# Where a decoder layer's expert gates are multiplied in, and which queue loads what that needs

## Chip, cores, metric

The kernel runs on one core of one Trainium2 chip. The metric is the device time in microseconds, the median of several executions.

## The reference

One layer of a decoder trunk for 576 tokens (512 of a prompt, 64 of samples) and 2048 channels. The change lies in its expert part (PEER): every token picks 16 of 16384 single-neuron experts in each of 8 heads.

```python
def _peer(h, w_query, sub_keys, u_tab, v_tab):
    ...
    eidx = jnp.take_along_axis(cidx, best_j, axis=-1)
    gate = jax.nn.softmax(best_s, axis=-1)
    ...
        u = u_tab[ib]
        a = jnp.einsum('bd,bhkd->bhk', hb, u).astype(jnp.float32)
        a = jax.nn.gelu(a, approximate=False) * gb
        return jnp.einsum('bhk,bhkd->bd', a.astype(v_tab.dtype), v_tab[ib])
```

## The kernel before

The expert part is computed densely. In the chunk phase TensorE multiplies all tokens by `peer_u`, in 128 chunks of 128 experts: each weight block of 128x1024 is loaded by SyncE's queue, rounded by ScalarE to a high part and split by GpSimd or VectorE into a low part, and a chunk takes two blocks, three products each. ScalarE applies Gelu into one of two staging buffers `gsp`, and GpSimd stores it to DRAM (`act_scr`). Meanwhile VectorE and TensorE build the gates of 384 of the tokens (TD) densely in DRAM (`gate_scr`), which ends at chunk 72. From then on groups of four chunks are fused: SyncE's queue loads the activations and the gates of a group, VectorE multiplies, ScalarE's queue stores the product back over the activations. In the value phase (16 rounds of 16 steps) TensorE multiplies the 384 tokens' products by `peer_v`, read back group by group as `gl`; VectorE adds up the results. The other 192 tokens' experts are gathered one by one: GpSimd picks the activations (`a_el`) and the rows of `peer_v` by indirect DMA, and VectorE accumulates 192 rows (`axpy`, "row products"), 12 to a round.

Of the kernel before, what the change touches and what calls it, by code (L numbers as in the profile page):

```python
# [92 lines left out]
FUSE_AT = [max(UA + UG + 3 + round(1.25 * g), GRP * g + 6) for g in range(NG - 1)]  # L93
# [74 lines left out]
def build(nc, d, o):  # L168
    ctx = ExitStack()
    with ctx:  # L170
# [107 lines left out]
        (fu_a, fu_g), e = run(rM + 2 * SGRP * TD * 4, ("fu_a", [P, 2, GRP, TD], F32), ("fu_g", [P, ND, GRP, GT], F32))  # L278
# [41 lines left out]
        def ring_b(t):  # L320
# [10 lines left out]
            oah oab m_done sc_mm sc_f ft_x ft_e ft_g tr_g trf_g oh g_mm g_ev fgl0 fgl1 fuz fst0 fst1 ahi a_rdy pas asp0 asp1 gl0 gl1  # L331
# [9 lines left out]
        def _(sp):  # L341
# [14 lines left out]
            def load(b):  # L356

                sp.wait_ge(s_lo, b - 1)
                sp.dma_start(raw[:, b % 2].rearrange("p m c -> p (m c)"), d["w"][b]).then_inc(s_raw[b % 2], 16)

            def fuse_inputs(g):

                u = g % 2
                if g >= 2:
                    sp.wait_ge(S[f"fst{u}"], 16 * (g // 2))
                if g:
                    sp.wait_ge(S["fuz"], GRP * g)
                for q in range(2):
                    sp.wait_ge(S[f"asp{q}"], 16 * (2 * g + 2))
                sp.dma_start(fu_a[:, u], d["asp"][GRP * g:GRP * (g + 1), :, 0:TD].rearrange("c p t -> p c t")  # L370
                             ).then_inc(S[f"fgl{u}"], 16)
                sp.dma_start(fu_g[:].rearrange("p b i t -> p b (i t)"),
                             d["g_scr"][0:ND, :, GRP * g:GRP * (g + 1)].rearrange("b j i t -> j b (i t)")
                             ).then_inc(S[f"fgl{u}"], 16)

# [7 lines left out]
            loads(2, B_U + 2 * FUSE_AT[0])  # L383

            for t in range(FUSE_AT[0], NCHUNK):
                for q in range(2):
                    load(B_U + 2 * t + q)
                if t == FUSE_AT[0]:
                    sp.wait_ge(S["g_ev"], 8 * ND + 2)
                    for u in range(2):  # L390
                        sp.wait_ge(S[f"gput{u}"], 16 * ((ND + 1 - u) // 2))
                if t in FUSE_AT:
                    fuse_inputs(FUSE_AT.index(t))
                if t == FUSE_AT[4] + 1:
                    for g in range(2):
                        sp.wait_ge(S[f"fst{g}"], 16)
                        gated_inputs(g, g)
# [8 lines left out]
            fuse_inputs(NG - 1)  # L406

            def values(s, loops=(), more=True):

                bl = [(r, 16 * n) for r, n in loops]  # L410
                for i in range(16):
                    if more and i in (2, 6):

                        u = i // 4
                        sp.wait_ge(S["a_rdy"], at_step(SGRP * s + GRP * (u + 1), [(r, SGRP * n) for r, n in loops]))
                        sp.wait_ge(S[f"fst{u}"], 16 * (NS - u) if loops else 16 * (s + 2))
                        gated_inputs(2 * s + 2 + u, u, loops)
                    b = 16 * s + i + 4
                    if more or i < 12:
                        sp.wait_ge(S["v_lo"], at_step(b - 3, bl))  # L420
                        value_load(b, loops)

            values(0)
            with sp.Fori(0, NS - 3) as i:
                values(1, [(i, 1)])
            values(NS - 2)
# [21 lines left out]
        def _(pool):  # L448
# [135 lines left out]
            def put(t, loops=(), per=1, more=True):  # L584

                bl, tl = [(r, 4 * per) for r in loops], [(r, 2 * per) for r in loops]
                if more:
                    split(B_U + 2 * t + 2, bl)
                    split(B_U + 2 * t + 3, bl)
                pool.wait_ge(s_free_b, at_step(N_SPILL + t + 1, tl))  # L590
                pool.dma_start(d["asp"][at_step(t, tl)], gsp[:, t % 2]).then_inc(S[f"asp{t % 2}"], 16)  # L591
# [16 lines left out]
            puts(UA + UG, NCHUNK - 2 - UA - UG)  # L608
            put(NCHUNK - 2)
            put(NCHUNK - 1, more=False)  # L610
# [27 lines left out]
            for u in range(2):  # L638
                pool.wait_ge(S[f"fst{u}"], 16 * NS)
# [25 lines left out]
        def _(act):  # L665
# [291 lines left out]

            def fused_out(g):

                act.wait_ge(S["fuz"], GRP * (g + 1))  # L960
                act.dma_start(d["asp"][GRP * g:GRP * (g + 1), :, 0:TD].rearrange("c p t -> p c t"), fu_a[:, g % 2]
                              ).then_inc(S[f"fst{g % 2}"], 16)
# [20 lines left out]
            for t in range(UA + UG, NCHUNK - 1):  # L983
                plain(t)
                if t - UA - UG < len(late):
                    relay(*late[t - UA - UG])
                if t - 1 in FUSE_AT:
                    fused_out(FUSE_AT.index(t - 1))
                if t >= NCHUNK - 5:
                    for c in range(2 * (t - NCHUNK + 5), 2 * (t - NCHUNK + 5) + 2):  # L990
                        high(c)
# [5 lines left out]
            fused_out(NG - 2)  # L997

            def values(s, loops=(), more=True):

                for i in range(16):
                    if more or i < 13:
                        value_high(16 * s + i + 3, loops)
                    if more and i >= 14:
                        for k in range(GRP):
                            high(SGRP * (s + 1) + GRP * (i - 14) + k, loops, True)
                    if s == 0 and not loops and i == 2:
                        fused_out(NG - 1)
# [59 lines left out]
        def _(dve):  # L1068
# [627 lines left out]
            def fused(g):  # L1696

                u = g % 2
                dve.wait_ge(S[f"fgl{u}"], 32 * (g // 2 + 1))
                for k in range(GRP):  # L1700
                    both = fu_a[:, u, k].rearrange("p (b t) -> p b t", b=ND)
                    v.tensor_tensor(both, both, fu_g[:, :, k], ALU.mult).then_inc(S["fuz"], 1)  # L1702

# [13 lines left out]
            def picked(g, loops=()):  # L1717

                dve.wait_ge(S[f"el{g % 2}"], at_step(16 * GR_X * (g // 2 + 1), loops, 16 * GR_X))
                c = bass.ds(at_step(GR_X * g, [(r, 2 * GR_X * n) for r, n in loops]), GR_X)  # L1720
                s = bass.ds(at_step(g, [(r, 2 * n) for r, n in loops]), 1)
                v.tensor_tensor(a_sel[:, c], a_el[:, c], g_sel[:, s].rearrange("p a b -> p (a b)"), ALU.mult
                                ).then_inc(S["a_sel"], 1)
                dve.wait_ge(S["a_sel"], at_step(g + 1, [(r, 2 * n) for r, n in loops]))

            def axpy(n, loops=()):

                i = n % GR_X
                dve.wait_ge(S[f"row{i}"], at_step(16 * (n // GR_X + 1), [(r, 2 * c) for r, c in loops], 16))
                kl = [(r, 2 * GR_X * c) for r, c in loops]  # L1730
                dve.wait_ge(S["axpy"], at_step(n + 2, kl))
                dst = acc if i < 4 else acc_x
                v.scalar_tensor_tensor(dst[:], row_buf(i), a_sel[:, bass.ds(at_step(n, kl), 1)], dst[:], ALU.mult,  # L1733
                                       ALU.add).then_inc(S["axpy"], 1)

            turns = (1, 2, 3, 4, 5, 6, 8, 9, 10, 11, 12, 13)

            def values(s, loops=(), more=True):

                bl = [(r, 16 * n) for r, n in loops]  # L1740
                tl = [(r, 8 * n) for r, n in loops]
                for i in range(16):
                    j = i // 2
                    if i % 2:
                        for m in range(2):
                            if m == 0:
                                dve.wait_ge(S["vt"], at_step(8 * s + j + 1, tl))
                            else:
                                dve.wait_ge(S["v_used"], at_step(16 * s + i + 1, bl))
                            xt = x[:, 2 * j + m, 0:TD]  # L1750
                            v.tensor_tensor(xt, xt, PS[:, (2 * j + m) % 8, 0:TD], ALU.add).then_inc(S["v_free"], 1)
                    if more and i >= 14:
                        for k in range(GRP):
                            low(SGRP * (s + 1) + GRP * (i - 14) + k, loops)
                    if more or i < 13:
                        value_low(16 * s + i + 3, loops)
                    if i in (0, 7):
                        picked(2 * s + i // 7, loops)
                    if s == 0 and not loops and i == 1:
                        fused(NG - 1)  # L1760
                    if i in turns:
                        axpy(2 * GR_X * s + turns.index(i), loops)
                    if not more and i == 13:
                        for q in range(2):
                            hi_lo(p_raw[:, q], p_hi[:, q], p_lo[:, q]).then_inc(S["p_done"], 1)
                    if not more and i >= 14:
                        split(B_PG + i - 14)

            for g in range(NG - 1):
                fused(g)  # L1770
            for c in range(SGRP):
                low(c)
            for b in range(3):
                value_low(b)
            values(0)
            dve.wait_ge(S["p"], 16)
            with dve.Fori(0, NS - 2) as i:
                values(1, [(i, 1)])
            values(NS - 1, more=False)
# [740 lines left out]
```

## Time and profile before

| | |
|---|---|
| time, median of 3 runs | 4815.26 us (4814.06 to 4817.86) |
| the profiled execution's own time | 4819.95 us |
| its span | 4818.3 us |
| TensorE busy | 4695.0 us (97%) |
| VectorE / ScalarE / GpSimd busy | 2625.6 (54%) / 1241.5 (26%) / 1359.5 us (28%) |
| mean granted clock of TensorE | 0.986 |
| moved by DMA | 960.13 MB, mean 199 GB/s |
| queues: ScalarE and SyncE / GpSimd | q1 30.2%, q10 11.3% / q0 16.5% of 16 engines' span |

The span is cut into events of five engines. A row of a group of instructions says how often it ran, how long all and one of them took, and how long its engine idled just before them, and for whom. "PEclk" is the share of the full clock that TensorE was granted. The two stages of the change lie between some 2690 us (chunk 72) and around 3455 us (the last chunk's end), and from there to the end of the value phase.

### The profile page before, as it was taken

The page shows a single profiled execution, that of the slowest core. Times are in us where ns is not written, and L with a number is a line of the kernel's source. Part 1 is how long each engine was busy: PE and PEld are TensorE (multiplying, and loading weights), DVE is VectorE, ACT ScalarE, POOL GpSimd, SP SyncE. Part 2 cuts the span into 40 slices and gives each one's busy share as a digit, 9 for nine tenths or more (in the row PEclk, how much of TensorE's full clock was granted, in tenths as well). Part 3 has the DMA queues.
Part 4 walks back from the last instruction along what each step waited for, and adds up shares of the span by engine and source line. Part 5 has one row for each costly group of instructions (what it writes and reads, how often), then busy time and mean ns, then how long its engine had stood idle before and what let it go on. Part 6 is the DMA issues. An engine that isn't in the chain of part 4 may idle for free.

```text
span 4818.3 us, 83540 instructions
## 1 busy us (share of the span) xinstructions
PE 4695.0 (97%) x33225; PEld 4625.1 (96%) x33225; DVE 2625.6 (54%) x4734; ACT 1241.5 (26%) x1633; POOL 1359.5 (28%) x959
## 2 busy tenths in 40 slices
PE   8999999999999999999999989999899999999997
PEld 8999999989999999999999989999899999999997
DVE  6644442334326799366666111110188888888844
ACT  4113332133222122211111111112222333323332
POOL 1000000010000034434343333334374444544310
PEclk9999999999999999999999999999999999999999
DMA  6553345545544443354555676754698988989522
GB/s 210 164 169 105 125 150 168 157 158 171 188 123 137 151 135 118 109 171 170 177 182 170 218 245 226 232 184 149 217 356 333 344 332 333 352 335 344 193 79 92
DMA packets 541119, 960.13 MB, mean 199 GB/s; under 512 B 36608, under 2 KB 397072, under 8 KB 514704
## 3 DMA queue, kind: packets, MB, share of 16 engines
q1 hardware_dynamic: 196928, 489.22, 30.2%
q0 software_dynamic: 56816, 309.56, 16.5%
q10 hardware_dynamic: 287232, 159.42, 11.3%
q8 instruction: 94, 1.54, 0.1%
q14 instruction: 49, 0.40, 0.0%
HBM read 850.71 MB, written 243.53 MB: 227 GB/s over the span
## 4 chain that ended last, share of the span: by engine, by line
PE 67%; issue 20%; POOL 7%; DVE 3%; DMA 2%; ACT 1%; ACTq 0%; POOLq 0%; SPq 0%; DVEq 0%
PE PS L1870 42%; PE PS L2346 22%; POOL w_lo L581 6%; POOL act_scr L591 1%; DMA act_scr<-fu_a 1%; DMA w_raw<-in_w 1%; DVE w_lo L1075 0%; PE PS L1978 0%; ACTq L706 0%; PE PS L2004 0%; PE PS L2262 0%; ACT w_hi L671 0%; DVE h_lo L1099 0%; PE PS L1992 0%; DVE ss L1105 0%
## 5 line engine op out<-in xcount | busy, mean ns | idle before, releaser
L1870 PE MATMUL PS<-h_hi,w_hi 128*128 128x288 f32 x7808 | 2337.4, 299 | 67.7 <-POOL w_lo L581 45.4
L1870 PE MATMUL PS<-h_lo,w_hi 128*128 128x288 f32 x7808 | 2314.4, 296 | 0.0
L1870 PE MATMUL PS<-h_hi,w_lo 128*128 128x288 f32 x7808 | 2314.3, 296 | 0.0
L1870 PEld LDWEIGHTS PS<-h_hi,w_hi 128*128 128x128 f32 x7808 | 1478.8, 189 | 100.5 <-POOL w_lo L581 48.0
L1870 PEld LDWEIGHTS PS<-h_lo,w_hi 128*128 128x128 f32 x7808 | 1479.8, 190 | 0.6
L1870 PEld LDWEIGHTS PS<-h_hi,w_lo 128*128 128x128 f32 x7808 | 1479.8, 190 | 0.0
L671 ACT ACTIVATE w_hi<-w_raw 128x1024 fp32r<-128x1024 f32 x522 | 553.2, 1060 | 2487.4 <-PE PS L1870 2321.9
L581 POOL TENSOR_TENSOR w_lo<-w_raw,w_hi 128x1024 fp32r<-128x1024 f32 x254 | 623.8, 2457 | 1476.5 <-ACT w_hi L671 1476.5
L1075 DVE TENSOR_TENSOR w_lo<-w_raw,w_hi 128x1024 fp32r<-128x1024 f32 x270 | 333.9, 1237 | 509.3 <-ACT w_hi L671 505.5
L1702 DVE TENSOR_TENSOR fu_a<-fu_a,fu_g 128x384 f32<-128x384 f32 x128 | 89.5, 760 | 673.0 <-DMA fu_g<-gate_scr 673.0
L623 POOL DMA_INDIRECT rows<-v_rows,row_i x160 | 215.5, 1347 | 409.9 <-DVE acc L1733 357.9
L1733 DVE SCALAR_TENSOR_TENSOR acc<-rows,a_sel,acc 128x2048 f32<-128x2048 f32 x128 | 300.5, 2348 | 17.1 <-POOL acc_x L640 17.1
L615 POOL DMA_INDIRECT a_el<-act_scr,act_i x192 | 281.4, 1466 | 61.7 <-issue 58.2
L2346 PE MATMUL PS<-a_hi,w_hi 128*128 128x384 f32 x1024 | 261.8, 336 | 20.9 <-DVE w_lo L1715 20.9
L2346 PE MATMUL PS<-a_lo,w_hi 128*128 128x384 f32 x1024 | 261.0, 335 | 0.0
L2346 PE MATMUL PS<-a_hi,w_lo 128*128 128x384 f32 x1024 | 260.7, 335 | 0.0
L2346 PE MATMUL PS<-a_hi,v_hi 128*128 128x384 f32 x1024 | 259.8, 334 | 0.0
L2346 PE MATMUL PS<-a_lo,v_hi 128*128 128x384 f32 x1024 | 259.7, 334 | 0.0
L2346 PE MATMUL PS<-a_hi,v_lo 128*128 128x384 f32 x1024 | 259.7, 334 | 0.0
L1650 DVE TENSOR_REDUCE g_st<-PS 128x512 f32<-128x1024 f32 x96 | 117.7, 1227 | 233.4 <-PE PS L2318 232.1
L981 ACT ACTIVATE w_hi<-w_raw 128x1024 fp32r<-128x1024 f32 x128 | 136.1, 1063 | 385.6 <-PE PS L2346 350.0
L981 ACT ACTIVATE v_hi<-v_raw 128x1024 fp32r<-128x1024 f32 x128 | 135.6, 1059 | 303.9 <-PE PS L2346 272.5
(314 smaller groups left out, 5106.8 us busy)
## 6 DMA issues: line engine op xcount, KB each, us to landing
w_raw<-in_w SPq DMA_DIRECT2D x652, 512.0 KB, 4.0
v_rows<-in_w ACTq DMA_DIRECT2D x512, 256.0 KB, 3.7
v_raw<-in_w SPq DMA_DIRECT2D x128, 512.0 KB, 6.8
act_scr<-gsp POOLq DMA_DIRECT2D x128, 288.0 KB, 4.0
gate_scr<-g_st POOLq DMA_DIRECT2D x12, 2048.0 KB, 8.7
fu_a<-act_scr SPq DMA_DIRECT2D x32, 768.0 KB, 6.2
fu_g<-gate_scr SPq DMA_DIRECT2D x32, 768.0 KB, 8.4
act_scr<-fu_a ACTq DMA_DIRECT2D x32, 768.0 KB, 3.6
```

The lines of the kernel that those rows point to most:

```text
L581: nc.gpsimd.tensor_tensor(wlo[:, b % 2], raw[:, b % 2], whi[:, b % 2].bitcast(F32), ALU.subtract).then_inc(s_lo, 1)
L591: pool.dma_start(d["asp"][at_step(t, tl)], gsp[:, t % 2]).then_inc(S[f"asp{t % 2}"], 16)
L615: pool.indirect_dma_start(a_el[:, n:n + 1], None, act_flat, bass.IndirectOffsetOnAxis(ap=act_i[:, n // GR_X, n % GR_X].unsqueeze(1), axis= ...
L623: pool.indirect_dma_start(row_buf(n % GR_X), None, v_rows, bass.IndirectOffsetOnAxis(ap=row_i[:, n // GR_X, n % GR_X].unsqueeze(1), axis=0 ...
L671: nc.scalar.activation(whi[:, b % 2], raw[:, b % 2], ACT.Copy).then_inc(s_hi, 1)
L981: nc.scalar.activation(v_slot(b)[1], v_slot(b)[0], ACT.Copy).then_inc(S["v_hi"], 1)
L1075: v.tensor_tensor(wlo[:, b % 2], raw[:, b % 2], whi[:, b % 2].bitcast(F32), ALU.subtract).then_inc(s_lo, 1)
L1650: v.tensor_reduce(g_st[:, u, :, 4 * n:4 * n + 4].rearrange("p i q -> p q i"), both, axis=AX.X, op=ALU.add).then_inc(S["g_ev"], 1)
L1702: v.tensor_tensor(both, both, fu_g[:, :, k], ALU.mult).then_inc(S["fuz"], 1)
L1733: v.scalar_tensor_tensor(dst[:], row_buf(i), a_sel[:, bass.ds(at_step(n, kl), 1)], dst[:], ALU.mult, ALU.add).then_inc(S["axpy"], 1)
L1870: ins = mm(dst[:, a], w[:, m, at + n], xx[:, k, a * TH:(a + 1) * TH], start=first and n == 0 and r == 0, stop=last and n == len(ks) - 1 an ...
L2346: ins = mm(PS[:, (2 * j + m) % 8, 0:TD], w[:, m, k % GRP], xx[:, k], start=k + r == 0, stop=k == SGRP - 1 and r == 2)
```

## The change

The first 19 groups of four chunks (76 chunks) are fused as before, but one every 2.7 chunks instead of 1.25, with one buffer `fu_a` instead of two, and their loads are issued from ScalarE's queue. For the last 52 chunks VectorE multiplies the gates into the staging buffer `gsp`, before GpSimd stores it; the gates are loaded by ScalarE's queue four chunks at a time. SyncE's queue issues weights, and the first two `gl` loads eight blocks before the end of the phase. In the value phase VectorE's work is written out for all 16 rounds in place of a loop, and its row products are spread otherwise: 7 in round 0, from step 7 on, 13 in rounds 1 to 5, 12 in the others.

```diff
-FUSE_AT = [max(UA + UG + 3 + round(1.25 * g), GRP * g + 6) for g in range(NG - 1)]
+G_PUT = (UA + UG) // GRP + 1
+T_PUT = GRP * G_PUT
+FUSE_AT = [T_PUT - 2 + round(2.7 * g) for g in range(G_PUT)]
+GATES_AT = [T_PUT - 3] + [GRP * g - 3 for g in range(G_PUT + 1, NG)]
...
-        (fu_a, fu_g), e = run(rM + 2 * SGRP * TD * 4, ("fu_a", [P, 2, GRP, TD], F32), ("fu_g", [P, ND, GRP, GT], F32))
+        (fu_a, fu_g, gates), e = run(rM + (2 * SGRP - 1) * TD * 4, ("fu_a", [P, GRP, TD], F32),
+                                     ("fu_g", [P, ND, GRP, GT], F32), ("gates", [P, 2, ND, GRP, GT], F32))
...
-            def load(b):
-
-                sp.wait_ge(s_lo, b - 1)
-                sp.dma_start(raw[:, b % 2].rearrange("p m c -> p (m c)"), d["w"][b]).then_inc(s_raw[b % 2], 16)
-
-            def fuse_inputs(g):
-
-                u = g % 2
-                if g >= 2:
-                    sp.wait_ge(S[f"fst{u}"], 16 * (g // 2))
-                if g:
-                    sp.wait_ge(S["fuz"], GRP * g)
-                for q in range(2):
-                    sp.wait_ge(S[f"asp{q}"], 16 * (2 * g + 2))
-                sp.dma_start(fu_a[:, u], d["asp"][GRP * g:GRP * (g + 1), :, 0:TD].rearrange("c p t -> p c t")
-                             ).then_inc(S[f"fgl{u}"], 16)
-                sp.dma_start(fu_g[:].rearrange("p b i t -> p b (i t)"),
-                             d["g_scr"][0:ND, :, GRP * g:GRP * (g + 1)].rearrange("b j i t -> j b (i t)")
-                             ).then_inc(S[f"fgl{u}"], 16)
...
-            loads(2, B_U + 2 * FUSE_AT[0])
-
-            for t in range(FUSE_AT[0], NCHUNK):
-                for q in range(2):
-                    load(B_U + 2 * t + q)
-                if t == FUSE_AT[0]:
-                    sp.wait_ge(S["g_ev"], 8 * ND + 2)
-                    for u in range(2):
-                        sp.wait_ge(S[f"gput{u}"], 16 * ((ND + 1 - u) // 2))
-                if t in FUSE_AT:
-                    fuse_inputs(FUSE_AT.index(t))
-                if t == FUSE_AT[4] + 1:
-                    for g in range(2):
-                        sp.wait_ge(S[f"fst{g}"], 16)
-                        gated_inputs(g, g)
+            loads(2, B_PG - 8)
+
+            sp.wait_ge(S["fst"], 16 * 2)
+            for g in range(2):
+                gated_inputs(g, g)
+            loads(B_PG - 8, B_PG)
...
-            fuse_inputs(NG - 1)
+            sp.wait_ge(S["fst"], 16 * G_PUT)
+            for u in range(2):
+                sp.wait_ge(S[f"asp{u}"], 16 * (PRE // 2))
...
-                        sp.wait_ge(S[f"fst{u}"], 16 * (NS - u) if loops else 16 * (s + 2))
...
-            values(0)
-            with sp.Fori(0, NS - 3) as i:
-                values(1, [(i, 1)])
-            values(NS - 2)
+            with sp.Fori(0, NS - 1) as i:
+                values(0, [(i, 1)])
             values(NS - 1, more=False)
...
-            def put(t, loops=(), per=1, more=True):
+            def put(t, loops=(), per=1, more=True, gated=False):
 
                 bl, tl = [(r, 4 * per) for r in loops], [(r, 2 * per) for r in loops]
                 if more:
                     split(B_U + 2 * t + 2, bl)
                     split(B_U + 2 * t + 3, bl)
-                pool.wait_ge(s_free_b, at_step(N_SPILL + t + 1, tl))
+                if gated:
+                    pool.wait_ge(S["fuc"], at_step(t - T_PUT + 1, tl))
+                else:
+                    pool.wait_ge(s_free_b, at_step(N_SPILL + t + 1, tl))
                 pool.dma_start(d["asp"][at_step(t, tl)], gsp[:, t % 2]).then_inc(S[f"asp{t % 2}"], 16)
 
...
-            puts(UA + UG, NCHUNK - 2 - UA - UG)
-            put(NCHUNK - 2)
-            put(NCHUNK - 1, more=False)
+            puts(UA + UG, T_PUT - UA - UG)
+            with pool.Fori(0, (NCHUNK - 2 - T_PUT) // 2) as i:
+                for u in range(2):
+                    put(T_PUT + u, [i], gated=True)
+            put(NCHUNK - 2, gated=True)
+            put(NCHUNK - 1, more=False, gated=True)
...
-            for u in range(2):
-                pool.wait_ge(S[f"fst{u}"], 16 * NS)
+            pool.wait_ge(S["fst"], 16 * G_PUT)
+            pool.wait_ge(S["fuc"], NCHUNK - GRP - T_PUT)
             nc.gpsimd.memset(acc_x[:], 0.0).then_inc(S["axpy"], 1)
...
+            def gates_in(g):
+
+                u = g % 2
+                if g == G_PUT:
+                    act.wait_ge(S["g_ev"], 8 * ND + 2)
+                    for q in range(2):
+                        act.wait_ge(S[f"gput{q}"], 16 * (ND // 2))
+                if g >= G_PUT + 2:
+                    act.wait_ge(S["fuc"], GRP * (g - 1 - G_PUT))
+                act.dma_start(gates[:, u].rearrange("p b i t -> p b (i t)"),
+                              d["g_scr"][0:ND, :, GRP * g:GRP * (g + 1)].rearrange("b j i t -> j b (i t)")
+                              ).then_inc(S[f"fgc{u}"], 16)
+
+            def fused_in(g):
+
+                if g:
+                    act.wait_ge(S["fst"], 16 * g)
+                for q in range(2):
+                    act.wait_ge(S[f"asp{q}"], 16 * (2 * g + 2))
+                act.dma_start(fu_a[:], d["asp"][GRP * g:GRP * (g + 1), :, 0:TD].rearrange("c p t -> p c t")
+                              ).then_inc(S["fgl"], 16)
+                act.dma_start(fu_g[:].rearrange("p b i t -> p b (i t)"),
+                              d["g_scr"][0:ND, :, GRP * g:GRP * (g + 1)].rearrange("b j i t -> j b (i t)")
+                              ).then_inc(S["fgl"], 16)
+
             def fused_out(g):
 
                 act.wait_ge(S["fuz"], GRP * (g + 1))
-                act.dma_start(d["asp"][GRP * g:GRP * (g + 1), :, 0:TD].rearrange("c p t -> p c t"), fu_a[:, g % 2]
-                              ).then_inc(S[f"fst{g % 2}"], 16)
+                act.dma_start(d["asp"][GRP * g:GRP * (g + 1), :, 0:TD].rearrange("c p t -> p c t"), fu_a[:]
+                              ).then_inc(S["fst"], 16)
...
                 if t - 1 in FUSE_AT:
                     fused_out(FUSE_AT.index(t - 1))
+                if t in GATES_AT:
+                    gates_in(G_PUT + GATES_AT.index(t))
+                if t in FUSE_AT:
+                    fused_in(FUSE_AT.index(t))
...
-            fused_out(NG - 2)
...
-                    if s == 0 and not loops and i == 2:
-                        fused_out(NG - 1)
...
             def fused(g):
 
-                u = g % 2
-                dve.wait_ge(S[f"fgl{u}"], 32 * (g // 2 + 1))
+                dve.wait_ge(S["fgl"], 32 * (g + 1))
                 for k in range(GRP):
-                    both = fu_a[:, u, k].rearrange("p (b t) -> p b t", b=ND)
+                    both = fu_a[:, k].rearrange("p (b t) -> p b t", b=ND)
                     v.tensor_tensor(both, both, fu_g[:, :, k], ALU.mult).then_inc(S["fuz"], 1)
+
+            def gated(t):
+
+                g, k = t // GRP, t % GRP
+                if k == 0:
+                    dve.wait_ge(S[f"fgc{g % 2}"], 16 * ((g - G_PUT) // 2 + 1))
+                dve.wait_ge(s_free_b, N_SPILL + t + 1)
+                both = gsp[:, t % 2, 0:TD].rearrange("p (b t) -> p b t", b=ND)
+                v.tensor_tensor(both, both, gates[:, g % 2, :, k], ALU.mult).then_inc(S["fuc"], 1)
 
             def low(c, loops=()):
...
-            turns = (1, 2, 3, 4, 5, 6, 8, 9, 10, 11, 12, 13)
+            turns = [(s, i) for s in range(NS)
+                     for i in ((7, 8, 9, 10, 11, 12, 13) if s == 0 else
+                               (1, 2, 3, 4, 5, 6, 7, 8, 9, 10, 11, 12, 13) if s < 6 else
+                               (1, 2, 3, 4, 5, 6, 8, 9, 10, 11, 12, 13))]
+            assert len(turns) == NK_G
...
-                    if i in (0, 7):
-                        picked(2 * s + i // 7, loops)
-                    if s == 0 and not loops and i == 1:
-                        fused(NG - 1)
-                    if i in turns:
-                        axpy(2 * GR_X * s + turns.index(i), loops)
-                    if not more and i == 13:
+                            low(SGRP * (s + 1) + GRP * (i - 14) + k)
+                    if not last or i < 13:
+                        value_low(16 * s + i + 3)
+                    if (s, i) in turns:
+                        n = turns.index((s, i))
+                        if n % GR_X == 0:
+                            picked(n // GR_X)
+                        axpy(n)
+                    if last and i == 13:
...
-            for g in range(NG - 1):
-                fused(g)
-            for c in range(SGRP):
-                low(c)
-            for b in range(3):
+            for t in range(T_PUT - 1, NCHUNK):
+                if t - 1 in FUSE_AT:
+                    fused(FUSE_AT.index(t - 1))
+                if t == NCHUNK - 1:
+                    dve.wait_ge(S["fst"], 16 * G_PUT)
+                    for c in range(SGRP):
+                        low(c)
+                    value_low(0)
+                if t >= T_PUT:
+                    gated(t)
+            for b in range(1, 3):
                 value_low(b)
-            values(0)
-            dve.wait_ge(S["p"], 16)
-            with dve.Fori(0, NS - 2) as i:
-                values(1, [(i, 1)])
-            values(NS - 1, more=False)
+            for s in range(NS):
+                values(s)
             dve.wait_ge(S["v_free"], NVT)
 
             def gathered(q):
```

## Rows read from the trace of the kernel before

**Rows 1.** The page's costliest groups of instructions: a weight product and the fused product.

```profile
L1870 PE MATMUL PS<-h_hi,w_hi 128*128 128x288 f32 x7808 | 2337.4, 299 | 67.7 <-POOL w_lo L581 45.4
...
L1702 DVE TENSOR_TENSOR fu_a<-fu_a,fu_g 128x384 f32<-128x384 f32 x128 | 89.5, 760 | 673.0 <-DMA fu_g<-gate_scr 673.0
```

**Rows 2.** Windows: stretch, length, then busy us (instructions) of each engine.

```profile
core 0: us, PE busy (x) PEld busy (x) DVE busy (x) ACT busy (x) POOL busy (x), PEclk, DMA share, GB/s
2700.00:3200.00 500.00, 454.57 (x3270) 452.02 (x3269) 66.64 (x104) 90.36 (x102) 179.22 (x102) 0.94 0.72 232
3200.00:3400.00 200.00, 200.00 (x1511) 200.00 (x1511) 16.70 (x16) 42.55 (x48) 83.12 (x48) 1.00 0.48 154
...
3475.00:3500.00 25.00, 6.98 (x25) 6.69 (x26) 7.89 (x11) 3.17 (x3) 6.66 (x7) 0.64 0.80 321
3600.00:4200.00 600.00, 600.00 (x3463) 600.00 (x3463) 519.45 (x487) 182.95 (x216) 294.15 (x217) 1.00 0.89 339
```

**Rows 3.** The chain of waits, 2800 to 3900 us: start, duration, what.

```profile
3012.30 3.54 DMA act_scr<-fu_a
...
3479.10 15.01 DMA act_scr<-fu_a
```

More of the change, by code:

```diff
@@ L330, in build @@
             tabf tabr tabn smalls ck0 ck1 cv0 cv1
-            oah oab m_done sc_mm sc_f ft_x ft_e ft_g tr_g trf_g oh g_mm g_ev fgl0 fgl1 fuz fst0 fst1 ahi a_rdy pas asp0 asp1 gl0 gl1
+            oah oab m_done sc_mm sc_f ft_x ft_e ft_g tr_g trf_g oh g_mm g_ev fgl fgc0 fgc1 fuz fuc fst ahi a_rdy pas asp0 asp1 gl0 gl1
             v_raw0 v_raw1 v_raw2 v_raw3 v_hi v_lo v_used v_free relaid index el0 el1 row0 row1 row2 row3 row4 row5
@@ L1715, in value_low, with picked, axpy, values @@
                 v.tensor_tensor(q[2], q[0], q[1].bitcast(F32), ALU.subtract).then_inc(S["v_lo"], 1)
[L1717 to L1726, printed above, removed]
+            def picked(g):
+                dve.wait_ge(S[f"el{g % 2}"], 16 * GR_X * (g // 2 + 1))
+                c = slice(GR_X * g, GR_X * (g + 1))
+                v.tensor_tensor(a_sel[:, c], a_el[:, c], g_sel[:, g], ALU.mult).then_inc(S["a_sel"], 1)
+                dve.wait_ge(S["a_sel"], g + 1)
+            def axpy(n):
                 i = n % GR_X
-                dve.wait_ge(S[f"row{i}"], at_step(16 * (n // GR_X + 1), [(r, 2 * c) for r, c in loops], 16))
-                kl = [(r, 2 * GR_X * c) for r, c in loops]
-                dve.wait_ge(S["axpy"], at_step(n + 2, kl))
+                dve.wait_ge(S[f"row{i}"], 16 * (n // GR_X + 1))
+                dve.wait_ge(S["axpy"], n + 2)
                 dst = acc if i < 4 else acc_x
-                v.scalar_tensor_tensor(dst[:], row_buf(i), a_sel[:, bass.ds(at_step(n, kl), 1)], dst[:], ALU.mult,
+                v.scalar_tensor_tensor(dst[:], row_buf(i), a_sel[:, n:n + 1], dst[:], ALU.mult,
                                        ALU.add).then_inc(S["axpy"], 1)
-            turns = (1, 2, 3, 4, 5, 6, 8, 9, 10, 11, 12, 13)
-            def values(s, loops=(), more=True):
-                bl = [(r, 16 * n) for r, n in loops]
-                tl = [(r, 8 * n) for r, n in loops]
+            turns = [(s, i) for s in range(NS)
[3 more added lines that the diff above has]
+            assert len(turns) == NK_G
+            def values(s):
+                last = s == NS - 1
                 for i in range(16):
@@ L1746, in values @@
                             if m == 0:
-                                dve.wait_ge(S["vt"], at_step(8 * s + j + 1, tl))
+                                dve.wait_ge(S["vt"], 8 * s + j + 1)
                             else:
-                                dve.wait_ge(S["v_used"], at_step(16 * s + i + 1, bl))
+                                dve.wait_ge(S["v_used"], 16 * s + i + 1)
                             xt = x[:, 2 * j + m, 0:TD]
                             v.tensor_tensor(xt, xt, PS[:, (2 * j + m) % 8, 0:TD], ALU.add).then_inc(S["v_free"], 1)
-                    if more and i >= 14:
+                    if not last and i >= 14:
@@ L1753, in values @@
                         for k in range(GRP):
-                            low(SGRP * (s + 1) + GRP * (i - 14) + k, loops)
-                    if more or i < 13:
-                        value_low(16 * s + i + 3, loops)
-                    if i in (0, 7):
-                        picked(2 * s + i // 7, loops)
-                    if s == 0 and not loops and i == 1:
-                        fused(NG - 1)
-                    if i in turns:
-                        axpy(2 * GR_X * s + turns.index(i), loops)
@@ L1763, in values @@
-                    if not more and i == 13:
+                            low(SGRP * (s + 1) + GRP * (i - 14) + k)
[7 more added lines that the diff above has]
+                    if last and i == 13:
+                        dve.wait_ge(S["p"], 16)
@@ L1764, in values @@
                         for q in range(2):
                             hi_lo(p_raw[:, q], p_hi[:, q], p_lo[:, q]).then_inc(S["p_done"], 1)
-                    if not more and i >= 14:
+                    if last and i >= 14:
                         split(B_PG + i - 14)
-            for g in range(NG - 1):
-                fused(g)
-            for c in range(SGRP):
-                low(c)
-            for b in range(3):
-                value_low(b)
-            values(0)
-            dve.wait_ge(S["p"], 16)
```

## The prediction

> The kernel is bound by TensorE, and where the change acts TensorE starves: between 2700 and 3200 us it idles 45.4 us, all of it before splits made by GpSimd [rows 1, 2]. The slowed clock (0.94) adds to that: 3270 products ran there, against 1511 per 200 us in the undisturbed stretch behind, so 507 are missing, or 67.1 us. At the start of the value phase, in 3475 to 3500 us, only 25 products ran where the rate is 3463 per 600 us; that loses 20.7 us. So 87.8 us can be had [rows 2].
>
> The chain shows the first cause: a store of a fused group has to land (3.54 us) before SyncE issues the next group's loads, and the weights of the next chunk are queued behind them. At the value start the last fused group's store takes 15.01 us; GpSimd's clearing, the first row product and the next split of weights on VectorE wait for it in turn [rows 3]. The change takes both orders away: the weights have SyncE's queue to themselves, 13 of 32 groups never go out and back, the last store lies ahead of the phase, and the first row product comes at step 7 of round 0.
>
> Added is one product for each of 52 chunks, 0.76 us by the like of it [rows 1], between Gelu and GpSimd's store; GpSimd is then still at its second split, so it costs nothing. Rounds 1 to 5 of the value phase get 13 row products instead of 12; VectorE is busy 519 of 600 us there and DMA 0.89 [rows 2]: close, but it fits. I leave 6.5 us for the handover between the phases and the burst of first rows: 4815.3 - 87.8 + 6.5 = 4734 us.
>
> The strongest way to a slower kernel: VectorE works in order, so late loads of a fused group hold the gate products behind them, and so GpSimd's store and its next splits; at 2 us for each of the 52 chunks that is 104 us, so 4831 us in all.
>
> Forecast 4734 us, range 4722 to 4765; faster 0.95, same 0.02, slower 0.03.

## The result

| | before | after |
|---|---|---|
| median | 4814.66 us (4813.53 to 4817.86, 4 runs) | 4726.90 us (4726.28 to 4728.72, 4 runs) |
| ratio of after to before, 95% interval | | 0.9817 (0.98 to 0.9834) |
| span of the profiled execution | 4818.3 us | 4725.7 us |

The change made the kernel 87.8 us faster, 1.8%, which is clear of the noise. The page of after:

```profile
span 4725.7 us, 83192 instructions
...
PE 4671.2 (99%) x33225; PEld 4604.1 (97%) x33225; DVE 2710.1 (57%) x4734; ACT 1242.0 (26%) x1633; POOL 1357.1 (29%) x959
...
DMA packets 527397, 939.73 MB, mean 199 GB/s; under 512 B 36193, under 2 KB 383345, under 8 KB 500977
...
q1 hardware_dynamic: 130368, 438.88, 26.8%
q0 software_dynamic: 56816, 309.56, 16.7%
q10 hardware_dynamic: 340064, 189.31, 14.1%
...
L1887 PE MATMUL PS<-h_hi,w_hi 128*128 128x288 f32 x7808 | 2327.2, 298 | 20.0 <-DVE h_lo L1105 11.0
...
L1716 DVE TENSOR_TENSOR gsp<-gsp,gates 128x384 f32<-128x384 f32 x52 | 112.7, 2166 | 375.8 <-ACT gsp L904 375.7
```

L1887 is the line that was L1870. Its idle time was 67.7 us before [rows 1] and is 20.0 us now; GpSimd's split of weights is no longer what it waits for. VectorE is busier, by 84.5 us (2625.6 before), and that costs nothing.

The windows of after, over the same stretches where the stage did not move, and over a stretch of the value phase as long as the one before (columns as in [rows 2]):

```profile
2700.00:3200.00 500.00, 500.00 (x3776) 500.00 (x3775) 121.41 (x93) 105.42 (x119) 211.69 (x118) 1.00 0.62 204
...
3510.00:4110.00 600.00, 600.00 (x3464) 600.00 (x3463) 529.37 (x491) 182.94 (x216) 309.42 (x225) 1.00 0.91 347
```

In 2700 to 3200 us 3776 products ran instead of 3270 [rows 2]: 506 more, which at 1511 per 200 us are 67.0 us. 45.4 us of them are idle time that is gone, the rest is the clock: granted at 0.94 there before, a mean over stretches at its two levels, and at 1.00 now. What TensorE waited for longest in the kernel before, the first in this stretch, the second at the start of the value phase:

```profile
PE PS L1870 <- POOL w_lo L581: 45.4, 10, 10.3
PE PS L2346 <- DVE w_lo L1715: 20.9, 2, 15.7
```

The start of the value phase is compared over 100 us that begin 12 us before the last Gelu of the chunk phase. Before:

```profile
3443.50:3543.50 100.00, 79.08 (x456) 78.47 (x455) 57.63 (x51) 21.91 (x25) 59.00 (x41) 0.90 0.81 298
```

After:

```profile
3376.00:3476.00 100.00, 100.00 (x600) 100.00 (x599) 70.74 (x74) 31.74 (x38) 52.81 (x43) 1.00 0.85 323
```

600 products instead of 456 are 144 more, or 24.9 us at the value phase's rate of 3463 per 600 us. The two stretches together give 91.9 us, and the two profiled spans differ by 92.6 us. The medians differ by 87.8 us only: the profiled execution before took 4819.95 us, 5.3 us more than the median.

### The profile page after: what moved, and what is told of

Its sections match the earlier page's. It is cut to its first block, busy times and chain, and to the rows that moved or that the text cites. A ratio compares the mean times of both kernels' runs of the same rounds, so it can differ in the third digit from the quotient of the medians.

```text
span 4725.7 us, 83192 instructions
## 1 busy us (share of the span) xinstructions
PE 4671.2 (99%) x33225; PEld 4604.1 (97%) x33225; DVE 2710.1 (57%) x4734; ACT 1242.0 (26%) x1633; POOL 1357.1 (29%) x959
## 4 chain that ended last, share of the span: by engine, by line
PE 96%; DVE 2%; issue 1%; ACT 0%; DMA 0%; ACTq 0%; POOL 0%; DVEq 0%; POOLq 0%
PE PS L1887 69%; PE PS L2363 23%; PE PS L2335 1%; PE PS L2279 0%; DVE w_lo L1081 0%; PE PS L1995 0%; PE PS L2021 0%; DVE h_lo L1105 0%; PE PS L2009 0%; DVE ss L1111 0%; DVE rot_s L1159 0%; ACT w_hi L651 0%; DVE x L1870 0%; PE PS L2101 0%; ACTq L686 0%
## 5 line engine op out<-in xcount | busy, mean ns | idle before, releaser
L1887 PE MATMUL PS<-h_hi,w_hi 128*128 128x288 f32 x7808 | 2327.2, 298 | 20.0 <-DVE h_lo L1105 11.0
L1887 PE MATMUL PS<-h_hi,w_lo 128*128 128x288 f32 x7808 | 2307.1, 295 | 0.0
L1887 PE MATMUL PS<-h_lo,w_hi 128*128 128x288 f32 x7808 | 2306.4, 295 | 0.0
L1887 PEld LDWEIGHTS PS<-h_hi,w_hi 128*128 128x128 f32 x7808 | 1471.0, 188 | 50.0 <-issue 33.7
L1887 PEld LDWEIGHTS PS<-h_lo,w_hi 128*128 128x128 f32 x7808 | 1471.7, 188 | 0.6
L1887 PEld LDWEIGHTS PS<-h_hi,w_lo 128*128 128x128 f32 x7808 | 1472.1, 189 | 0.0
L1716 DVE TENSOR_TENSOR gsp<-gsp,gates 128x384 f32<-128x384 f32 x52 | 112.7, 2166 | 375.8 <-ACT gsp L904 375.7
```

The lines of the kernel that those rows point to most:

```text
L1716: v.tensor_tensor(both, both, gates[:, g % 2, :, k], ALU.mult).then_inc(S["fuc"], 1)
L1887: ins = mm(dst[:, a], w[:, m, at + n], xx[:, k, a * TH:(a + 1) * TH], start=first and n == 0 and r == 0, stop=last and n == len(ks) - 1 an ...
```

## What held TensorE up in the chunk phase

The waits of SyncE's own queue in the kernel before, 2700 to 3200 us (us in total, times, longest). L359 loads weights; L370 and L372 load a fused group, behind the waits of L363 to L369:

```profile
SPq L359 <- POOL w_lo L581: 251.6, 44, 10.2
SPq L370 <- DMA act_scr<-fu_a: 130.6, 17, 14.0
SPq L369 <- DVE fu_a L1702: 36.5, 12, 6.5
```

In 17 of the 26 fusings there the queue stood before a group's load until the store of the group two before it had landed, 130.6 us in all. The timeline of that queue shows what stands behind:

```profile
2885.22 0.38 SPq L370 DMA_DIRECT2D fu_a<-act_scr  x1
2885.66 0.50 SPq L372 DMA_DIRECT2D fu_g<-gate_scr  x1
2886.21 2.13 SPq L359 DMA_DIRECT2D w_raw<-in_w  x2
2902.43 0.38 SPq L370 DMA_DIRECT2D fu_a<-act_scr  x1
2902.85 0.51 SPq L372 DMA_DIRECT2D fu_g<-gate_scr  x1
2903.40 13.87 SPq L359 DMA_DIRECT2D w_raw<-in_w  x4
```

And ScalarE's timeline around it (in brackets the idle time and what ended it):

```profile
2897.08 0.64 ACTq L961 DMA_DIRECT2D act_scr<-fu_a  x1
2911.09 1.06 ACT L671 ACTIVATE w_hi<-w_raw 128x1024 fp32r<-128x1024 f32 x1 [13.77 <-DMA w_raw<-in_w]
```

And from the chain of waits, the store and then the weights:

```profile
2897.08 5.33 DMA act_scr<-fu_a
2904.79 7.53 DMA w_raw<-in_w
```

ScalarE issues the store at a chunk's end (2897.08), it lands 5.33 us later, SyncE issues the waiting group's loads (2902.43) and only then the weights (2903.40), which come 7.7 us after that. ScalarE waited 13.77 us for them, and GpSimd's split and TensorE behind it. With one group every 1.25 chunks, a group comes two or three chunks behind the group whose buffer it takes over. That buffer's store is issued at the end of the chunk behind its group's, and where the distance is only two chunks, the load is due in the queue by then.

## The experiments

Theory: the order of waits in SyncE's queue starves TensorE, and it takes both to do so, the shared queue and the dense pace. Rival: the traffic itself, 31 groups out to DRAM and back. For the start of the value phase the theory is that VectorE waits in its fixed order for picks and for the clearing that needs the last store; the rival is the last group's own trip.

### pace_only: the kernel before, fused less densely

```diff
-FUSE_AT = [max(UA + UG + 3 + round(1.25 * g), GRP * g + 6) for g in range(NG - 1)]
+FUSE_AT = [max(UA + UG + 3 + round(1.6 * g), GRP * g + 6) for g in range(NG - 1)]
```

> The kernel before with one number changed: groups are fused one every 1.6 chunks instead of 1.25. All 32 groups still go out to DRAM and back, still through SyncE's queue. Theory (order in the queue at too dense a pace): SyncE's queue loads a group only after the store of the group two before it; at 1.25 that store is often issued only at the end of the chunk in which the load is due, and the weights queue behind; with groups at least three chunks apart by twos it has landed. Then nearly all of the 67.1 us lost in the chunk phase comes back: about 4749 us, TensorE's idle time before GpSimd's splits under 8 us. Rival (traffic and a shared queue: 31 groups of 2.3 MB read and written, and 1.5 MB of loads ahead of the weights): the bytes and the queue are as before, so half of the stall or more stays: 4780 to 4815 us.

Measured: 4750.21 us (4748.79 to 4752.26) against 4817.74 us, ratio 0.9861 (0.9844 to 0.9877): 67.5 us from one number. Its windows, and the waits of SyncE's queue in 2700 to 3200 us:

```profile
2700.00:3200.00 500.00, 500.00 (x3776) 500.00 (x3775) 90.97 (x99) 105.46 (x119) 209.74 (x118) 1.00 0.75 239
```

```profile
SPq L359 <- POOL w_lo L581: 409.6, 78, 6.3
SPq L370 <- DMA act_scr<-fu_a: 17.7, 7, 2.9
SPq L369 <- DVE fu_a L1702: 6.5, 10, 1.4
```

At 1.6 a group comes three or four chunks behind the one whose buffer it takes over, and the store has mostly landed: the wait for stores fell from 130.6 to 17.7 us, and its longest from 14.0 to 2.9 us. TensorE ran as many products in the 500 us as in the changed kernel, while the page counts the same 960.13 MB as before and the DMA share in this stretch is higher than before (0.75 to 0.72). The rival on traffic is out.

### rows_later_only: the kernel before with only the value phase's row products moved

VectorE's program of the value phase is that of the changed kernel, written out without a loop; cut from its diff:

```diff
-            turns = (1, 2, 3, 4, 5, 6, 8, 9, 10, 11, 12, 13)
+            turns = [(s, i) for s in range(NS)
+                     for i in ((7, 8, 9, 10, 11, 12, 13) if s == 0 else
+                               (1, 2, 3, 4, 5, 6, 7, 8, 9, 10, 11, 12, 13) if s < 6 else
+                               (1, 2, 3, 4, 5, 6, 8, 9, 10, 11, 12, 13))]
...
+                    if s == 0 and i == 1:
+                        fused(NG - 1)
+                    if (s, i) in turns:
```

> The kernel before with only the value phase's VectorE program of the changed kernel: the first picks and row products from step 7 of round 0, 13 in rounds 1 to 5, written out without a loop; the last group's product stays at step 1. Theory: the 20.9 us of idle time and the slow clock around it at the start of the value phase come from VectorE's waits for the picks (11.9 us) and for the clearing behind the last group's store (17.1 us); both are off its path when its first row product is 30 us later, so about 24 us come back although the last group still goes out and back: 4791 us. Rival (the last group's trip to DRAM itself holds the phase up, by VectorE's place in its order or by the transfers): less than 10 us come back, 4805 to 4815 us.

Measured: 4799.29 us (4796.03 to 4799.71), ratio 0.996 (0.9946 to 0.9975): 18.5 us back, between the two forecasts (about 24 us, and less than 10 us). Counted by the gain it is nearer to the theory; the time itself lies 8.3 us over the theory's 4791 and 5.7 us under the rival's 4805 us. The 100 us around the phase's start, and VectorE's timeline there:

```profile
3441.90:3541.90 100.00, 94.68 (x565) 93.78 (x564) 62.62 (x65) 29.14 (x35) 52.77 (x40) 1.00 0.87 327
```

```profile
3471.05 1.23 DVE L1715 TENSOR_TENSOR w_lo<-w_raw,w_hi 128x1024 fp32r<-128x1024 f32 x1 [7.99 <-ACT w_hi L981]
3472.19 1.96 DVE L1702 TENSOR_TENSOR fu_a<-fu_a,fu_g 128x384 f32<-128x384 f32 x4
3474.07 1.22 DVE L1715 TENSOR_TENSOR w_lo<-w_raw,w_hi 128x1024 fp32r<-128x1024 f32 x1
```

The same place in the kernel before:

```profile
3474.84 0.17 DVE L1722 TENSOR_TENSOR a_sel<-a_el,g_sel 128x6 f32<-128x6 f32 x1 [11.87 <-DMA a_el<-act_scr,act_i]
...
3477.11 1.96 DVE L1702 TENSOR_TENSOR fu_a<-fu_a,fu_g 128x384 f32<-128x384 f32 x4
3496.14 2.37 DVE L1733 SCALAR_TENSOR_TENSOR acc<-rows,a_sel,acc 128x2048 f32<-128x2048 f32 x1 [17.07 <-POOL acc_x L640]
3498.43 1.21 DVE L1715 TENSOR_TENSOR w_lo<-w_raw,w_hi 128x1024 fp32r<-128x1024 f32 x1
```

Before, the split at 3498.43 stood behind both waits, 11.87 and 17.07 us. With the row products later it runs at 3474.07, right behind the last group's product, although that group's store takes as long as before (GpSimd waited 17.06 us for it here too). 565 products ran instead of 456, or 18.9 us. Against the 600 of the changed kernel 35 products are still missing, 6.1 us, of which 5.3 us are idle time. Here ScalarE waited 9.87 us for the weights of the first of these splits, in the changed kernel 3.68 us. The trace points at the last group's loads, and so for this remainder at the rival: SyncE issued these weights at 3460.82 us, right behind the two loads (3459.85 and 3460.27), and they came 9.1 us after their issue; in the changed kernel, with no such loads ahead, they came 3.7 us after it. It was not tried alone.

### pace_and_rows: both edits on the kernel before

The diffs of the two experiments above, together.

> Both of the other two edits on the kernel before: pace 1.6 and the later row products; no gate product in the staging buffer, nothing moved to ScalarE's queue. Theory: the two account for all of the gain, so 4725 to 4732 us, as the changed kernel (4726.9 us). Rival: the gate products in the staging buffer, or the queue, carry part of it: 4745 us or more.

Measured: 4730.05 us (4726.72 to 4735.89), ratio 0.9824 (0.9807 to 0.984). That is 87.7 us less than the kernel before, measured beside it, the whole gain within what can be told apart, without any gate product in the staging buffer and with every load of a fused group in SyncE's queue. The separate gains add up: 67.5 and 18.5 make 86.0 us. The trace of one execution, though, shows a start of the value phase that is not as good as the changed kernel's:

```profile
3369.10:3469.10 100.00, 95.72 (x562) 94.81 (x561) 62.13 (x65) 29.04 (x35) 51.62 (x40) 0.98 0.87 324
```

38 products fewer than 600 are 6.6 us. The two profiled spans are alike all the same (4725.5 and 4725.7 us), because the first Gelu of its chunk phase came at 1716.17 us and that of the changed kernel at 1723.07 us, ahead of everything that differs. Single executions differ by such amounts before the change is reached. So the changed kernel may be some 6 us better at the handover between the phases, and the whole times don't resolve it.

### early_rows: the changed kernel with the row products put back

```diff
-            turns = [(s, i) for s in range(NS)
-                     for i in ((7, 8, 9, 10, 11, 12, 13) if s == 0 else
-                               (1, 2, 3, 4, 5, 6, 7, 8, 9, 10, 11, 12, 13) if s < 6 else
-                               (1, 2, 3, 4, 5, 6, 8, 9, 10, 11, 12, 13))]
+            turns = [(s, i) for s in range(NS) for i in (1, 2, 3, 4, 5, 6, 8, 9, 10, 11, 12, 13)]
...
+                    if i in (0, 7):
+                        picked(2 * s + i // 7)
```

> The changed kernel with only the picks and row products put back to their old places (picks at steps 0 and 7, products from step 1, 12 in each round). The last group's store no longer lies in the phase, so of the two waits of VectorE only that for the picks is left (11.9 us before, of which TensorE idled 5.2 us). Theory: 4731 to 4736 us, TensorE idle 4 to 9 us at the phase's start. Rival (the row products' later place alone made the gain at the phase's start): some 20 us lost, 4745 to 4750 us. Third possibility (13 products a round cost something later): faster than 4726.9 us by up to 3 us.

Measured: 4732.18 us (4729.29 to 4735.78) against 4817.74 us, ratio 0.9822 (0.9806 to 0.9839). That is 5.3 us over the changed kernel's 4726.90 us; but each was measured beside its own runs of the kernel before, and the gains over those, 85.6 and 87.8 us, differ by 2.2 us, within their intervals. TensorE's one wait at the phase's start, and VectorE's timeline:

```profile
PE PS L2359 <- DVE w_lo L1729: 3.6, 1, 3.6
```

```profile
3407.48 0.17 DVE L1735 TENSOR_TENSOR a_sel<-a_el,g_sel 128x6 f32<-128x6 f32 x1 [10.46 <-DMA a_el<-act_scr,act_i]
...
3413.18 2.37 DVE L1744 SCALAR_TENSOR_TENSOR acc<-rows,a_sel,acc 128x2048 f32<-128x2048 f32 x1 [3.34 <-POOL acc_x L620]
```

The wait for picks is as it was (10.46 us), that for the clearing fell from 17.07 to 3.34 us because the last store lies ahead of the phase. So either cure, a last group fused earlier or a later first row product, takes most of the stall at the phase's start away: 85.6 us less the 67.5 us of the pace are 18.1 us for the first, and the second alone won 18.5 us. The second on top of the first is worth 2 to 5 us, which the times hardly resolve; in the trace it is TensorE's wait of 3.6 us. The third possibility, that 13 products a round cost something, did not show.

### queue_only: the kernel before at its dense pace, the groups' loads from ScalarE's queue

```diff
-                if t in FUSE_AT:
-                    fuse_inputs(FUSE_AT.index(t))
...
+            def fused_in(g):
...
+                if g >= 2:
+                    act.wait_ge(S[f"fst{u}"], 16 * (g // 2))
+                if g:
+                    act.wait_ge(S["fuz"], GRP * g)
...
+                act.dma_start(fu_a[:, u], d["asp"][GRP * g:GRP * (g + 1), :, 0:TD].rearrange("c p t -> p c t")
+                              ).then_inc(S[f"fgl{u}"], 16)
...
+                if t == FUSE_AT[-1] - 1:
+                    fused_in(NG - 2)
+                elif t in FUSE_AT[:-1]:
+                    fused_in(FUSE_AT.index(t))
```

> The kernel before, at its dense pace of one group every 1.25 chunks and with all 32 groups out and back, but the loads of groups 0 to 30 are issued from ScalarE's queue at the end of their chunk, as the changed kernel does it, and so one chunk later than SyncE's queue did; SyncE's queue keeps the weights (and the last group's loads). The value phase is as before. With the pace alone at 1.6 the kernel took 4750.21 us. Theory: what starves TensorE is that weights wait in the same queue behind a load that waits for a store, so taking the loads out of that queue is enough too, whatever the pace: 4748 to 4756 us. Rival (the dense pace itself is too much, wherever the loads are issued: ScalarE's queue then waits for stores and products and holds the Gelus and the weights' high parts instead): 4770 to 4815 us, with TensorE's idle time before GpSimd's splits at 20 us or more.

Measured: 4750.77 us (4748.53 to 4755.38) against 4818.55 us, ratio 0.9864 (0.9848 to 0.988): 67.8 us. The windows of 2700 to 3200 us and ScalarE's timeline at one fusing:

```profile
2700.00:3200.00 500.00, 500.00 (x3776) 500.00 (x3775) 75.91 (x108) 103.89 (x118) 208.63 (x119) 1.00 0.79 251
```

```profile
2800.19 0.63 ACT L918 ACTIVATE gsp<-PS 128x576 f32<-128x576 f32 x1
2804.61 0.39 ACTq L974 DMA_DIRECT2D act_scr<-fu_a  x1
2805.17 0.39 ACTq L965 DMA_DIRECT2D fu_a<-act_scr  x1
2805.59 1.25 ACTq L967 DMA_DIRECT2D fu_g<-gate_scr  x1
2806.94 1.06 ACT L665 ACTIVATE w_hi<-w_raw 128x1024 fp32r<-128x1024 f32 x1 [6.11 <-issue]
```

TensorE never stalled in this stretch, at the densest pace and with the highest DMA share of all, 0.79. ScalarE did stand 6.11 us behind a product and the issues, but the weights it rounds next had been loaded meanwhile, and TensorE was still busy with the block before. The rival is out: the dense pace as such is harmless. The run does not separate the queue from the moment of issue, though. Each group's loads come one chunk later than they did in SyncE's queue, and by then the store that they need has landed: of ScalarE's waits in this stretch none is for a group's store, where SyncE's queue waited 130.6 us for them. Loads issued one chunk later from SyncE's queue, or as early as before from ScalarE's, were not tried.

## Why the prediction was right, and where a term was off

**The main cause.** 67 of the 88 us come from SyncE's queue in the chunk phase. It issues in order, and a load of a fused group that had to wait for the store of an earlier group held the weights' loads behind it; TensorE idled 45.4 us between 2700 and 3200 us and ran part of the rest at a lower granted clock (0.94 on average, 1.00 now). The prediction named that order and sized it at 67.1 us; the traces show 506 more products in that stretch, 67.0 us. What it left open is which part of the change cures it. Two kernels show that either part is enough: with only the pace lowered from one group every 1.25 chunks to one every 1.6, all loads still in SyncE's queue, the kernel took 4750.2 us, 67.5 us less; with only the groups' loads moved to ScalarE's queue, at the old pace, 4750.8 us, 67.8 us less. The waits of SyncE's queue for stores between 2700 and 3200 us, 130.6 us before, fell to 17.7 us in the first. In the second no load waits for a group's store at all: the move also put the loads one chunk later, when the store had landed, so it is open whether the other queue alone, at the old moment, would have cured the stall.

**Fewer groups out and back.** The prediction counted it among the cures: "13 of the 32 groups never go out and back". In the chunk phase nothing of the gain needs it. The two kernels just named moved as many bytes as the kernel before, 960.13 MB, and won the whole 67 us, with a higher DMA share (0.75 and 0.79 against 0.72) in the very stretch. Its effect lies in the next step: it brings the last store ahead of the value phase.

**The start of the value phase.** The prediction took 20.7 us for it, and named one chain: the last group's store, then GpSimd's clearing, the first row product and the next split of weights. It left out the wait ahead of that chain: VectorE stood 11.87 us for the gathered activations (the picks) before it stood 17.07 us for the clearing, and the first of TensorE's two waits there, 5.2 of 20.9 us, falls behind the picks. The runs show: with only the picks and row products moved to step 7 the kernel before became 18.5 us faster (4799.3 us), although the last group still went out to DRAM in the phase. With its picks and row products put back to their old steps the changed kernel took 4732.2 us, 85.6 us less than the kernel before and so 18.1 us beyond what the lower pace wins, and VectorE's wait for the clearing was 3.3 us instead of 17.1 us. So the two parts of the change overlap here; each alone wins most of it. The prediction counted the missing products in 25 us only, from 3475 to 3500 us; over 100 us around the phase's start 144 more products ran, 24.9 us. That its 67.1 and 20.7 us add up to the very 87.8 us that the medians differ by is therefore in part luck: the two profiled executions give 91.9 us for the two stretches.

**The reserve of 6.5 us** for the handover and the burst of first rows is the term that was off, and with it the whole difference between the gain of 81.3 us that was forecast and the 87.8 us measured. It measured nothing: TensorE did not wait once in the 100 us around the handover (600 products, busy 100.00 us).

**The gate product was mis-sized but free, as forecast.** In each of the last 52 chunks VectorE multiplies the gates into the staging buffer before GpSimd stores it. The prediction gave this product 0.76 us; it took 2.17 us on average, 112.7 us for 52. The row of fused products that it took the 0.76 us from is a mean over two speeds, 0.55 us and over 2 us. The reason given for its costing nothing, that GpSimd is still at its second split, held only in part: the product outlasts the split, and GpSimd waited 1.08 us for it before most of its stores. That vanishes in the 2.36 us for which GpSimd then still waits for ScalarE:

```profile
3112.82 0.55 POOL L568 DMA_DIRECT2D act_scr<-gsp  x1 [1.08 <-DVE gsp L1716]
3115.72 2.40 POOL L555 TENSOR_TENSOR w_lo<-w_raw,w_hi 128x1024 fp32r<-128x1024 f32 x1 [2.36 <-ACT w_hi L651]
```

500 of 500 us of TensorE are busy. The feared chain to a slower kernel, gate products held behind a late group's load, did not form.

**Thirteen row products a round fit, as forecast.** In 600 us near the start of the value phase VectorE was busy 529.4 us instead of 519.5 us, DMA 0.91 instead of 0.89, and TensorE ran 3464 products instead of 3463.

**What the larger part of the diff adds.** With the pace lowered to one group every 1.6 chunks and the later row products, nothing else of the change, the kernel took 4730.1 us (ratio to before 0.9824, 0.9807 to 0.984), against 0.9817 (0.98 to 0.9834) for all of the change. The gate products in the staging buffer and the loads in ScalarE's queue, the larger part of the diff, add nothing that the times resolve; only the trace of the handover hints at some 6 us (562 products in its 100 us instead of 600).

## What to carry to other kernels

SyncE's queue issued in order here, and its waits for stores, 130.6 us in 500, held the weights. So before counting bytes ask for every load what the loads in front of it wait for. A load that waits for a store belongs far enough behind that store; three or four chunks instead of two or three did it here. Another queue did it too, together with an issue one chunk later. The same holds for an engine's program: work whose inputs land late (here gathered picks, and a buffer that a store must first free) goes behind the splits that TensorE needs next. When a large change bundles several cures, try its cheapest part alone: one number in the schedule was worth 67.5 us here.

## What the runs showed of the hardware

Moving the groups' loads to another queue and one chunk later changed no byte and won 67.8 us. The Trainium skill, in "DMA: Bandwidth & Descriptors", section "Issuing engines are not separate DMA queues", says that DMAs issued from several engines run on the same 16 DMA engines, and that issuing from several saves only the sequencer's time to initiate them. The issues were small here too, 0.38 and 0.51 us for a group's two loads. But an issuing queue also spends the time of its waits, and what stands behind them waits too: SyncE's queue waited 130.6 us for stores between 2700 and 3200 us. No run here shows what the change of queue alone saves, as the loads came later as well.

A gate product of VectorE, with both inputs in SBUF, took four times as long beside one of GpSimd's splits. The 52 gate products, minimum, median and maximum in ns, then three of them, and GpSimd's splits beside the first two:

```profile
L1716 DVE TENSOR_TENSOR gsp<-gsp,gates x52: 547/2311/2577, 2741.0 to 3388.7; 128x384 f32<-128x384 f32 x52
```

```profile
3364.24 2.32 DVE L1716 TENSOR_TENSOR gsp<-gsp,gates 128x384 f32<-128x384 f32 x1 [10.40 <-ACT gsp L904]
3376.97 2.31 DVE L1716 TENSOR_TENSOR gsp<-gsp,gates 128x384 f32<-128x384 f32 x1 [10.40 <-ACT gsp L904]
...
3388.68 0.56 DVE L1716 TENSOR_TENSOR gsp<-gsp,gates 128x384 f32<-128x384 f32 x1 [4.51 <-ACT gsp L904]
```

```profile
3363.75 2.40 POOL L555 TENSOR_TENSOR w_lo<-w_raw,w_hi 128x1024 fp32r<-128x1024 f32 x1 [3.95 <-ACT w_hi L651]
...
3376.47 2.39 POOL L555 TENSOR_TENSOR w_lo<-w_raw,w_hi 128x1024 fp32r<-128x1024 f32 x1 [3.95 <-ACT w_hi L651]
```

The first two begin 0.5 us after the start of a split of 2.4 us and end 0.4 us after its end; the last, with no split beside it, takes 0.56 us. Of all 52 four met no split, and these took 0.55 or 0.56 us. The Trainium skill, in "GPSIMD Engine Reference", section "1. Specifications", says that GpSimd shares its SBUF interfaces with VectorE and contends with VectorE instructions that have two SBUF inputs; the trace agrees, with 2.31 us beside 0.56 us. The split lost nothing to a gate product that began after it: 47 of the 48 took 2.39 or 2.40 us, as most did in the kernel before. Where VectorE began first, with the four fused products of a group, GpSimd lost a little too; the four begin at 3102.89 us and take 4.17 us, where four with no split beside them take 1.96 us:

```profile
3103.00 2.70 POOL L555 TENSOR_TENSOR w_lo<-w_raw,w_hi 128x1024 fp32r<-128x1024 f32 x1 [2.35 <-ACT w_hi L651]
```
